# Second block rewritten up to its experts: one combined norm, recurrent levels between projection tiles, attention by head pairs, norm factors applied late

### What is the reference?

```python
def hybrid_layer(x, xc, c, ...):              # x comes out of the first block's final rmsnorm
    h = _rms(x) * norm1_w * (1.0 + sc1) + sh1
    hc = _rms(xc) * norm1_w * (1.0 + mod_c[1]) + mod_c[0]
    p, pc = h @ w_in, hc @ w_in[:, OFF_KV:OFF_G]
    ya = chunk_mlp(p[..., :OFF_B], w_s, b_s)   # u * (w_s @ _rms(v) + b_s), u and v by gelu
    q = apply_rope(_rms(p[..., OFF_B:OFF_KV]...) * q_norm_w, cos, sin)
    k, v = jnp.split(p[..., OFF_KV:OFF_C]..., 2, axis=2)
    k = apply_rope(_rms(k) * k_norm_w, cos, sin)
    ...                                        # kc, vc of the context, no rope
    yb = latent_attention(q, k, v, kc, vc)     # 8 query heads on 2 key heads, 512 keys
    o, o_c = hgrn_bidir(p[..., OFF_C:OFF_G], pc[...], lb, ctx_out)
    yc = hgrn_out(o, p[..., OFF_G:], hgrn_norm_w)
    x = x + g1 * (jnp.concatenate([ya, yb, yc], axis=-1) @ w_out)
    h2 = _rms(x) * norm2_w * (1.0 + sc2) + sh2
    return x + g2 * hier_moe(h2, ...)          # 32 experts in 4 groups, 2 per token
...
# hgrn_scan, one direction, in chunks: bc is the cumulative sum of log_f
decay = jnp.where(tri, jnp.exp(jnp.where(tri, diff, 0.0)), 0.0)      # diff = b[t] - b[s]
scores = jnp.einsum('bhtk,bhsk,bhtsk->bhts', qi, ki, decay)
o = jnp.einsum('bhts,bhsv->bhtv', scores, vi) + jnp.einsum('bhtk,bhkv->bhtv', qi * jnp.exp(bi), s)
```

### What was edited?

- The first block's final norm and the second block's first norm are taken as one: one sum of squares weighted by f2 + EPS (f2 is the final gain squared) gives the factor of both. The context is loaded, summed (on GpSimd) and normalized during the last feed-forward.
- The projections come in another order. The forget gates go first. The keys take one tile with both key heads (two before, one head each, duplicated).
- Both directions of a level go into one product per head, chunk and tile, of 128 columns, merged by one mask. The nine products of the recurrence stand between the projection tiles.
- Queries and keys are rotated by a shuffle on VectorE (a product with a permutation before); the query's norm factor goes into the scale of the exponential.
- Attention takes two heads of different key heads at once, 8 pairs, with the weights of one head scaled on GpSimd.
- Token squares, transposes and logits are taken from the not yet normalized x2 between the tiles of the output product; the factor and shift are put on at the end.
- The first expert weights are loaded from the end of attention on. ScalarE puts scale and shift on half of the gathered tokens, VectorE on the other half (before: two plain copies by ScalarE).

```diff
@@ SyncE: loads
+                if key == ("ffn", 2 * DEPTH - 1, NS + 1):
+                    sp.wait_ge(h_ready, 6 * C)
+                    sp.dma_start(x2n[:, 1], ctx_in).then_inc(second_loaded, 16)
...
-            sp.wait_ge(raw_done, RAW_FILLS)
+            sp.wait_ge(y2_ready, Y2_ALL)
+            for b in (2, 3, 4, 5):
+                big(0, b)
+            for b in (0, 1):
+                sp.wait_ge(out2_done, 4 * b + 4)
+                big(0, b)
@@ TensorE: norm, projections, levels
-            for c in range(C):
-                pe.wait_ge(sq2_ready, c + 1)
-                pe.matmul(ps[:, 2, 0:KEYS], ones, sq2[:, c % 4], start=c == 0, stop=c == C - 1).then_inc(sq2_used, 1)
+                last = pe.matmul(ps[:, 0, 0:SEQ], f2eps[:, c], last_sq[:, c], start=c == 0, stop=c == C - 1)
+            last.then_inc(last_summed, 1)
...
-            features(0, KEYS, False)
-            features(1, SEQ, True)
-            features(2, SEQ, True)
-            tokens(3, 256, 2)
-            features(4, SEQ, True)
...
+            gram(0)
+            w = raw_slot(("in2", "zv"), C, SEQ)
+            evicted2("zb0")
+            tokens(w, 2, 0, SEQ, 0)
+            gram(1)
+            tokens(w, 2, SEQ, SEQ, 1).then_inc(proj_ready, 1)
...
+            gram(2)
+            evicted2("zb1")
+            tokens(w, 3, 0, SEQ, 2)
+            gram(3)
@@ TensorE: gram(n)
+                    sides = lev[:, n % 2].rearrange("p (b x m) -> p b x m", x=4, m=half)
+                    for i in range(2):
+                        for c in range(2):
+                            blocks = slice((2 * i + c) * (P // 2 // half), (2 * i + c + 1) * (P // 2 // half))
+                            for hh in range(2):
+                                rows, at = slice(64 * hh, 64 * hh + 64), (2 * i + c) * P
+                                last = pe.matmul(ps[:, b0 + hh, at:at + P], lev_k[rows, n % 2, i, c * P:c * P + P], sides[rows, blocks, 2:0:-1], start=True, stop=True)
@@ TensorE: attention and output
+            for p in range(N_PAIRS):
+                turn2(p)
+                if p + 2 < N_PAIRS:
+                    scores2(p + 2)
+                if p >= 1:
+                    values2(p - 1)
...
+            def output2(o):
+
+                pe.wait_ge(x2_ready, o + 1)
+                for t in range(2):
+                    tok = x2[:, o, t * P:t * P + P]
+                    pe.matmul(ps[:, 3, t * (GROUPS + E):(t + 1) * (GROUPS + E)], tok, wr2[:, o], start=False, stop=False)
+                    pe.transpose(ps[:, 4 + 2 * t + o // 4, (o % 4) * P:(o % 4) * P + P], tok, ident)
+                pe.wait_ge(sq3_ready, o + 1)
+                for t in range(2):
+                    at = 2 * (GROUPS + E) + 2 * t
+                    last = pe.matmul(ps[:, 3, at:at + 2], sq3[:, o, t * P:t * P + P], ones[:, 0:2], start=False, stop=o == C - 1 and t == 1)
@@ VectorE: levels
+            def level(n):
+
+                dve.wait_ge(level_exp_ready, n + 1)
...
+                for side in range(2):
...
+                    nc.vector.tensor_tensor(to, own[:, :, :, 3 * side], k[:, :, :, side], ALU.mult)
+                both = lev[:, n % 2].rearrange("p (b x m) -> p b x m", x=4, m=half)[:, :, 2:0:-1]
+                q = flat(hq).rearrange("p (b s m) -> p b s m", s=2, m=half)
+                nc.vector.tensor_tensor(both, both, q, ALU.mult).then_inc(level_ready, 1)
+            def merge(n):
+
+                dve.wait_ge(gram_ready, n + 1)
...
+                nc.vector.copy_predicated(S_acc, mask, ps[:, b0:b0 + 2, :].rearrange("p b (c t) -> p (b c) t", t=P)).then_inc(gram_used, 1)
+            for n in range(3, CROSS + 1):
+                level(n)
+                if n + 1 <= CROSS:
+                    difference(n + 1)
+                merge(n - 1)
```

More of the change, by code:

```diff
@@ L57 @@
 for _key in FILLS:
-    if _key not in HALF_AT:
+    if _key[0] == "mod":
         RAW_AT[_key] = len(RAW_AT)
@@ L65 @@
 IN_AT = {"d": 0, "r": 6}
-PIECES = [4 if key[0] == "in" and TILES[2 * key[2]][1] == "v" else 1 for key in FILLS]
+PIECES_OF = {("in2", "k"): 2, ("in2", "q01"): 4, ("in2", "q23"): 4}
+PIECES = [4 if key[0] == "in" and TILES[2 * key[2]][1] == "v" else PIECES_OF.get(key, 1) for key in FILLS]
 ROPE = {x: i for i, x in enumerate(x for x, t in enumerate(TILES) if t[1] in "qk")}
@@ L191, in constants @@
     put("one", np.ones((P, 1)))
+    put("eps2", np.full((P, 1), EPS * EPS))
     return con
@@ L317, in build @@
[L317 to L324, removed]
@@ new lines, in build, with pair_of, pair_factors, factor_at @@
+        N_PAIRS = 2 * len(HEAD_PAIRS)
+        Y2_ALL = 2 + N_PAIRS
+        def pair_of(p):
+            a, b = HEAD_PAIRS[p // 2]
+            return a, b, p % 2
+        def pair_factors(x, p):
+            a, _, i = pair_of(p)
+            at = 8 * i + 4 * (a // 2)
+            return x[:, at:at + 4:3] if a % 2 == 0 else x[:, at + 2:at:-1]
+        def factor_at(head, i):
+            return 8 * i + 2 * (head % 4) + head // 4
+        def flat(a):
+            return a.rearrange("p a b -> p (a b)")
@@ L392, in build @@
         ident, ones, half_ones = K("ident"), K("ones"), K("half_ones")
         ident16, causal16 = K("ident16").bitcast(bf16), K("causal").bitcast(bf16)
-        eps, one = K("eps"), K("one")
+        eps, one, eps2 = K("eps"), K("one"), K("eps2")
+        axial_swap = [i ^ 16 for i in range(32)]
         gain = V("norms", 6 * C)
@@ L465, in _ @@
                     sp.dma_start(slot(m % NS, 2, D), both).then_inc(slot_full[m % NS], 16)
+                elif key[0] == "in2":
+                    projection2(key[1], m % NS)
+                elif key[0] == "out2":
+                    both = stream_out2[2 * key[1]:2 * key[1] + 2].rearrange("o p n -> p o n")
+                    sp.dma_start(slot(m % NS, 2, D), both).then_inc(slot_full[m % NS], 16)
                 else:
@@ new lines, in _, with keys, queries @@
+            last.then_inc(last_summed, 1)
+            for c in range(C):
+                last = pe.matmul(ps[:, 1, 0:SEQ], ones, last_sq[:, c], start=c == 0, stop=c == C - 1)
+            last.then_inc(last_summed, 1)
+            def keys(w, b, chunks=range(C)):
+                for c in chunks:
+                    last = pe.matmul(ps[:, b, 0:KEYS], w[:, c], x2n[:, :, c], start=c == 0, stop=c == C - 1)
+                return last
+            def queries(w, b, i):
+                for c in range(C):
+                    last = pe.matmul(ps[:, b, i * SEQ:i * SEQ + SEQ], w[:, i, c], x2n[:, 0, c], start=c == 0, stop=c == C - 1)
+                return last
@@ new lines, in tokens, with evicted2 @@
+            def tokens(w, b, at, n, t):
+                for c in range(C):
+                    last = pe.matmul(ps[:, b, at:at + n], x2n[:, t // 2, c, t % 2 * P:t % 2 * P + P], w[:, c], start=c == 0, stop=c == C - 1)
+                return last
+            def evicted2(name):
+                pe.wait_ge(proj2_evac, TILE2[name])
+            pe.wait_ge(ctx_ready, C)
+            w = raw_slot(("in2", "zf"), 2, C, P)
+            for c in range(C):
+                pe.wait_ge(x2n_ready, c + 1)
+                last = keys(w[:, 0], 0, (c,))
@@ new lines, in _ @@
+            last.then_inc(proj_ready, 1)
+            mod_rows(DEPTH * MOD_MIX)
+            pe.wait_ge(last_std_ready, 2)
+            keys(w[:, 1], 1).then_inc(proj_ready, 1)
+            mod_turn(DEPTH * MOD_MIX)
+            pe.wait_ge(spread_ready, 2)
+            for c in range(C):
+                last = pe.matmul(ps[:, 6, 0:GROUPS + E], sh2b[:, c], w_r[:, c], start=c == 0, stop=c == C - 1)
+            last.then_inc(brow_ready, 1)
+            w = raw_slot(("in2", "zb"), 2, C, P)
+            keys(w[:, 0], 2).then_inc(proj_ready, 1)
@@ new lines, in _ @@
+            gram(0)
[4 more added lines that the diff above has]
+            tokens(w, 2, SEQ, SEQ, 1).then_inc(proj_ready, 1)
+            evicted2("hg")
+            pe.wait_ge(decayed_ready, 1)
+            for i in range(8):
+                last = pe.transpose(ps[:, i // 4, (i % 4) * P:(i % 4) * P + P], decay_g[:, i // 2, (i % 2) * P:(i % 2) * P + P], ident)
+            last.then_inc(kd_turned, 1)
@@ new lines, in _ @@
+            gram(2)
+            evicted2("zb1")
+            tokens(w, 3, 0, SEQ, 2)
+            gram(3)
+            tokens(w, 3, SEQ, SEQ, 3).then_inc(proj_ready, 1)
+            gram(4)
+            w = raw_slot(("in2", "k"), C, P)
+            evicted2("zvc")
+            keys(w, 3, range(0, 4))
+            gram(5)
+            evicted2("zvx")
+            pe.wait_ge(kdT_ready, 2)
+            for i in range(4):
+                for t in range(2):
+                    for hh in range(2):
+                        head = (i % 2) * 2 + hh
+                        last = pe.matmul(ps[64 * hh:64 * hh + 64, 2, i * 64:i * 64 + 64], kdT[:, 2 * i + t, 64 * hh:64 * hh + 64],
+                                         zv[:, 2 + t, head * 64:head * 64 + 64], start=t == 0, stop=t == 1)
@@ new lines, in _ @@
```

(220 more changed lines are left out.)

850 lines of the change are left out of this document (390 added, 460 removed).

### Where does the old version spend its time?

The page is one execution under the profiler, slowest core; times in us unless marked ns, Lnnn a source line. Parts: engine busy times, 40 slices in busy tenths (PEclk is TensorE's granted clock), DMA queues, the critical chain, the costliest instruction groups (busy, mean ns, idle before and its releaser), DMA issues.

```text
span 1954.5 us, 30697 instructions
## 1 busy us (share of the span) xinstructions
PE 1855.4 (95%) x12738; PEld 1511.9 (77%) x12738; DVE 876.7 (45%) x1505; ACT 712.9 (36%) x1164; POOL 110.0 (6%) x123
## 2 busy tenths in 40 slices
PE   7999999999999999999999979957989999999997
PEld 7999988999999999889999946754665445444454
DVE  6655666765557655666766433284430000000000
ACT  5444444554445444554544432322221111111211
POOL 1000123100000000321100000000000000000000
PEclk9999999999999999999999989966989999999999
DMA  9555554455545555654555523100069999999993
GB/s 377 173 175 171 194 194 181 170 190 173 173 154 192 173 173 171 205 183 177 196 191 176 191 73 108 43 12 1 12 258 366 421 422 425 421 427 420 421 426 137
DMA packets 66628, 427.31 MB, mean 219 GB/s; under 512 B 5712, under 2 KB 24400, under 8 KB 32336
## 3 DMA queue, kind: packets, MB, share of 16 engines
q1 hardware_dynamic: 66368, 422.58, 57.4%
q10 hardware_dynamic: 144, 3.08, 0.4%
HBM read 424.59 MB, written 1.05 MB: 218 GB/s over the span
## 4 chain that ended last, share of the span: by engine, by line
PE 86%; DVE 5%; ACT 3%; issue 3%; POOL 1%; DMA 1%; POOLq 1%; DVEq 0%; SPq 0%; ACTq 0%
PE ps L508 15%; PE ps L510 15%; PE ps L509 15%; PE ps L1057 11%; PE ps L1084 6%; PE ps L842 4%; PE ps L1038 3%; PE ps L1030 3%; PE ps L993 1%; PE ps L852 1%; ACT w_split L1118 1%; PE ps L592 1%; DVE arena L1906 1%; PE ps L974 1%; DVE w_split L1486 1%
## 5 line engine op out<-in xcount | busy, mean ns | idle before, releaser
L1486 DVE TENSOR_TENSOR w_split<-ring,w_split 128x1024 fp32r<-128x1024 f32 x336 | 419.8, 1255 | 368.0 <-ACT w_split L1118 367.0
L508 PE MATMUL ps<-x_hi,w_split 128*128 128x272 f32 (+1 forms) x1856 | 541.7, 292 | 13.0 <-DVE w_split L1486 12.7
L510 PE MATMUL ps<-x_hi,w_split 128*128 128x272 f32 (+1 forms) x1856 | 535.1, 288 | 0.0
L509 PE MATMUL ps<-x_lo,w_split 128*128 128x272 f32 (+1 forms) x1856 | 533.1, 287 | 0.0
L1118 ACT ACTIVATE w_split<-ring 128x1024 fp32r<-128x1024 f32 x336 | 352.0, 1054 | 367.7 <-PE ps L510 367.4
L508 PEld LDWEIGHTS ps<-x_hi,w_split 128*128 128x128 f32 x1856 | 350.7, 189 | 23.4 <-issue 21.1
L509 PEld LDWEIGHTS ps<-x_lo,w_split 128*128 128x128 f32 x1856 | 350.7, 189 | 0.2
L510 PEld LDWEIGHTS ps<-x_hi,w_split 128*128 128x128 f32 x1856 | 350.6, 189 | 0.0
L1057 PE MATMUL ps<-ring,arena 128*64 128x512 f32 x1024 | 226.5, 594 | 1.0 <-ACT arena L1444 1.0
L508 PE MATMUL ps<-hid_hi,w_split 128*128 128x272 f32 (+1 forms) x704 | 201.7, 287 | 3.8 <-DVE arena L1552 3.8
L510 PE MATMUL ps<-hid_hi,w_split 128*128 128x272 f32 (+1 forms) x704 | 201.7, 286 | 0.0
(11 more groups left out here) (339 smaller groups left out, 1994.5 us busy)
## 6 DMA issues: line engine op xcount, KB each, us to landing
ring<-stream_expert SPq DMA_DIRECT2D x96, 2048.0 KB, 12.1
ring<-stream_ffn SPq DMA_DIRECT2D x131, 1024.0 KB, 4.9
ring<-stream_in SPq DMA_DIRECT2D x31, 1024.0 KB, 5.0
ring<-stream_mod SPq DMA_DIRECT2D x24, 1024.0 KB, 7.0
ring<-stream_in SPq DMA_DIRECT2D x32, 256.0 KB, 3.8
ring<-stream_out SPq DMA_DIRECT2D x8, 1024.0 KB, 6.7
ring<-stream_out SPq DMA_DIRECT2D x8, 512.0 KB, 3.6
con<-tables ACTq DMA_DIRECT2D x1, 3009.0 KB, 13.6
```

The costliest lines, as they stand in the source:

```text
L508: pe.matmul(to, w[:, 0, k], hi, start=first, stop=False)
L509: pe.matmul(to, w[:, 0, k], lo, start=False, stop=False)
L510: return pe.matmul(to, w[:, 1, k], hi, start=False, stop=last_)
L1486: nc.vector.tensor_tensor(w[:, 1], half_of(n), w[:, 0].bitcast(fp32), ALU.subtract).then_inc(split_ready, 1)
```

### What were the times without the change?

| | before |
|---|---|
| median of 3 executions (lowest to highest) | 1957.72 us (1954.95 to 1960.44) |
| the profiled execution's span | 1954.5 us |
| TensorE matmul busy | 1855.4 us (95%) |
| VectorE busy | 876.7 us (45%) |
| ScalarE busy | 712.9 us (36%) |
| GpSimd busy | 110.0 us (6%) |
| transfers, mean over the span | 219 GB/s |
| chain that ended last, largest shares | TensorE 86%, VectorE 5%, ScalarE 3% |

### Did it help?

Faster: a run takes 4.4% less time than it did.

The changed kernel took 1870.48 us (median of 4 executions, 1866.34 to 1871.43) beside 1956.36 us for the kernel before, also of 4: a ratio of 0.9555, with a 95% interval of 0.9543 to 0.9568. That is 85.9 us less. The profiled execution's span is 1868.2 us.

A forecast was written before the change was run, and what follows sets the result against it. From last feed-forward to first expert it saw a chain of waits, not a full engine. Attention 80 us earlier (head's 19 included), later stages adjusted, gather near 1381: 75 us saved, 1957.7 - 75 = 1883 us, 8 in 10 between 1862 and 1908.

The forecast's parts named there:

- Levels fit under TensorE: Recurrent levels placed between projection tiles: VectorE merges once per level instead of twice and its work fits under TensorE.
- the slower side: Level loop stalls TensorE at nine products, clock stays 0.62 through projections: some 65 us more, about 1965 us; chance 0.02.
- The head, with the context loaded early and one norm for two, saves 19 us: Before the first projection: projection starts 9 to 10 us after 1127.5, saving 19 us.
- Attention starts near 1272: Projections and recurrence: attention about 135 us after the first projection, 80 us earlier than before, the head's 19 us included.
- The remaining 28 us: Between first projection and attention, beyond 107 us of projections: level products, states, output of the recurrence and mixing.
- Attention takes 48 us: Attention in pairs: one loop from weights through transposes and values to the copies, 48 us against 46 before.
- The output product, with logits, transposes and sums between its tiles, takes 47 us: After attention: product keeps 27.89 us, added small products reload weights, 47 us in all; slightly shorter route to gather, near 1381.
- Experts unchanged: After the gather: TensorE and transfers both full for 498 us, so starting the weights earlier gives nothing.

### Why was the prediction right, and where it missed?

It forecast 1883 us, between 1862 and 1908; 1870.48 us is inside, 12.5 us below the middle. That it came so near is in part luck: attention started 12 us sooner than forecast and the output product was 11 us shorter, but attention was 13 us longer.

**Main cause.** The recurrence no longer stands alone between projections and attention. The way from the first projection to attention fell from 197.1 to 125.2 us, which is 71.8 of the 85.9 us. Before, the gates, states, levels, output and norm of the recurrence took 83.3 us of the chain there, at a granted clock between 0.50 and 0.71 over most of it, and TensorE did not multiply for about 33 us of the stretch; now it is busy throughout. Two things did it, and the order is the smaller one. With the nine products put back in a block, and nothing changed in their operations, the kernel took 22.0 us longer, and with the whole recurrence behind all projections 25.2 us, of which 24.5 lie in this stretch. The larger part is left even in that serial order: there the stretch takes 149.7 us, 47 us less than before. From the chains of the two serial orders these are 13.8 us in the levels, 11.1 in the output of the recurrence, 9.8 in the projections (113.8 to 104.0 us), and about 13 in gates, states and norm. In the levels one merge instead of two shows directly: put back in a block, a level takes 3.85 us, where the kernel before took 5.28 with two merges of 1.3 us. Not all of the 47 us is smaller work: in the serial order that was run the gates still lie under projection tiles, and 4.7 us of the norm still lie within attention. No run undid these parts one by one, so the split rests on the traces; only for the output does a run show a part, 4.0 us, below.

**Levels fit under TensorE: right.** Doubling every product and every merge while they stand between the tiles cost 6.5 us, less than the 8.7 us that eight more products of 1.09 us take and nothing for 9 us of VectorE merges. The forecast of the slower side, VectorE stalling TensorE at each product, did not come (it was given as 1965 us, though the 65 us that it named lead from 1883 to 1948 only). ScalarE's gates, a chain of 15 us with five table loads of 1.28 us, lie under two projection tiles too (TensorE busy 14.60 of 15.30 us).

**The head, with the context loaded early and one norm for two, saves 19 us: right in mechanism, a little small.** It saved 21.6 us; the first projection starts 7.0 us after the sums begin, not 9 to 10. This rests on the two chains, as no run put the late load back.

**Attention starts near 1272: 12 us too late.** It started at 1260.19, about 2 us of that from the head. The forecast priced 57,344 columns of projections at 107 us by a row that ran at a granted clock of 0.91; at 1.00 the tiles in the chain come to about 100 us. The remaining 28 us became 25.6: nine level products of 1.1 us, and the output of the recurrence, 4.1 us where it was 15.3. Of that fall of 11.2 us, 4.0 are the order of issue: with the two head halves issued one after the other again, the 24 products took 8.11 us at the full clock. The other 7.2 us go with the clock (0.50 before, 1.00 now).

**Attention takes 48 us: the step that failed.** It took 61.1. The loop from the weights through transposes and values to the copies was named rightly, but the scaling on GpSimd was given no time: it took 1.84 us where VectorE takes 0.49, in every one of eight pairs, and TensorE's gaps went with a clock of 0.69. With both weights scaled on VectorE, attention took 50.8 us and the kernel 1860.59 us, 9.9 us less. The GPSIMD Engine Reference of the Trainium skill, in its section on engine selection, calls VectorE the engine for elementwise work, GpSimd about half as fast with two inputs and near line rate with one. The trace agrees for two inputs (the rotation's product of 128x512 took 1.28 us on GpSimd; a product of that size takes 0.69 on VectorE); for this scaling, one tensor by a factor per partition, it does not, 1.83 against 0.49 us, and the measurement decides. A further 4.7 us (3.26, 0.75 and 0.69 us on VectorE) are the norm of the recurrence's output, which came ahead of attention before and which the change moved into its first pair; they are still in the 50.8.

**The output product, with logits, transposes and sums between its tiles, takes 47 us: mis-sized.** From its first product to the last sum it took 35.7 us. Each output tile took 3.56 us of products and about 0.9 us for its six small ones (0.14 to 0.15 us for the logits and transposes), not the 2.4 us that the forecast amounts to. The way from the logits to the gather did not get shorter, 16.3 us after 15.6.

**Experts unchanged: right, nearly.** 498.1 us became 494.9 after the gather. Loading the first weights after the output product, as before, changed nothing (1868.77 us). The 3.2 us come pass by pass, 29.51 us a pass where it was 29.75: ahead of the product that makes a pass's output, ScalarE made two copies of 0.60 and 0.50 us in turn before, and makes one of 0.61 us behind transposes of 0.45 now. No run took this apart.

### What carries over to other kernels?

When one engine waits through a stage whose work another engine sets, look for independent products that can stand between its steps: the stage then costs only the first engine's share. Before moving work to a third engine to balance a loop, check whether the loop's chain goes through it; GpSimd was idle here, and still was the wrong place. A stage's old time at a low granted clock is a bad measure for the same products in a full stretch, and small products on separate halves of the partitions should alternate.

### What did the runs show of the hardware?

Products that use different halves of the partitions run side by side when they are issued alternately: 4.08 us against 8.11 for the same 24. The Trainium skill, TensorEngine Tiling (Array Packing), under Key Properties, says that tiles work independently and can load and multiply in parallel; the trace agrees.

The granted clock followed the gaps. The recurrence's block of products with VectorE between them had 0.59, the same products between projections 1.00; attention with GpSimd in its loop 0.69, without it 0.86. The serial levels were thus paid twice, in waiting and in slower products (a crossing product of 2.08 us in the block, 1.09 between the tiles).

The chain's names can mislead. In the last pair of attention it has 3.95 us that the profile lays to nothing and 1.90 us of GpSimd's queue. The timeline shows the same loop as in the other pairs: GpSimd's scaling ended at 1310.33, TensorE's transposes and values followed until 1313.41, VectorE's copy and reciprocal came at 1313.45 and 1314.08, and GpSimd's next scaling at 1314.34, after an idle time of 4.00 us that the reciprocal ended.
